# Experts-in stage: routing steps laid between the gate quads, one-hots split between VectorE and ScalarE

**Trace summary.** The page is one execution under the profiler, slowest core; times in us unless marked ns, Lnnn a source line. Parts: engine busy times, 40 slices in busy tenths (PEclk is TensorE's granted clock), DMA queues, the critical chain, the costliest instruction groups (busy, mean ns, idle before and its releaser), DMA issues. The chain is left out here.

```text
span 5029.7 us, 57753 instructions
## 1 busy us (share of the span) xinstructions
PE 4327.7 (86%) x21725; PEld 3581.8 (71%) x21725; DVE 3500.4 (70%) x5910; ACT 1431.3 (28%) x1806; POOL 1512.1 (30%) x844
## 2 busy tenths in 40 slices
PE   4987888578898898979999955998898978899997
PEld 1951688577777776768888745977776767788886
DVE  2468565426869696858888733179696876788887
ACT  1230100122343342422222231233342424222222
POOL 0000111000212122257777600002212221677774
PEclk8988999789999999989999977999999989999999
DMA  3235100124675757598888601355757666888885
GB/s 124 67 124 195 51 1 1 34 101 168 209 231 195 231 194 238 174 316 289 291 291 289 229 19 50 129 179 197 230 195 240 204 229 201 311 287 291 291 292 176
DMA packets 435029, 951.03 MB, mean 189 GB/s; under 512 B 32608, under 2 KB 185440, under 8 KB 429408
## 3 DMA queue, kind: packets, MB, share of 16 engines
q1 hardware_dynamic: 188000, 534.59, 31.9%
q0 software_dynamic: 73728, 268.47, 15.3%
q10 hardware_dynamic: 173056, 144.72, 8.6%
HBM read 794.56 MB, written 153.09 MB: 188 GB/s over the span
## 5 line engine op out<-in xcount | busy, mean ns | idle before, releaser
L578 PE MATMUL p1ups<-hi,p1uwhi 128*128 128x512 f32 x1024 | 429.5, 419 | 96.1 <-DVE p1uwlo L667 95.9
L578 PE MATMUL p0ups<-hi,p0uwhi 128*128 128x512 f32 x1024 | 429.0, 419 | 95.6 <-DVE p0uwlo L667 95.5
L657 POOL DMA_INDIRECT p1uring<-in_urows,p1eidx x128 | 186.5, 1457 | 924.8 <-DVE p1ew L763 692.1
L657 POOL DMA_INDIRECT p0uring<-in_urows,p0eidx x128 | 184.9, 1445 | 927.1 <-DVE p0ew L763 694.5
L877 PE MATMUL p1vps<-p1vwhi,p1vvhi 128*128 128x512 f32 x1024 | 399.4, 390 | 32.3 <-DVE p1vwlo L841 32.3
L877 PE MATMUL p0vps<-p0vwhi,p0vvhi 128*128 128x512 f32 x1024 | 399.7, 390 | 30.0 <-DVE p0vwlo L841 30.0
L823 POOL TENSOR_TENSOR p1vvlo<-p1vraw,p1vvhi 128x1024 fp32r<-128x1024 f32 x128 | 360.9, 2820 | 190.5 <-ACT p1vvhi L809 190.4
L823 POOL TENSOR_TENSOR p0vvlo<-p0vraw,p0vvhi 128x1024 fp32r<-128x1024 f32 x128 | 355.6, 2778 | 196.1 <-ACT p0vvhi L809 196.1
L578 PE MATMUL p1ups<-lo,p1uwhi 128*128 128x512 f32 x1024 | 410.9, 401 | 0.0
L578 PE MATMUL p1ups<-hi,p1uwlo 128*128 128x512 f32 x1024 | 410.2, 401 | 0.0
L578 PE MATMUL p0ups<-hi,p0uwlo 128*128 128x512 f32 x1024 | 410.1, 400 | 0.0
(11 more groups left out here) (473 smaller groups left out, 10505.6 us busy)
## 6 DMA issues: line engine op xcount, KB each, us to landing
p0uraw<-in_u SPq DMA_DIRECT2D x128, 512.0 KB, 4.8
p0vraw<-in_vrows SPq DMA_DIRECT2D x128, 512.0 KB, 4.3
p1uraw<-in_u SPq DMA_DIRECT2D x128, 512.0 KB, 4.6
p1vraw<-in_vrows SPq DMA_DIRECT2D x128, 512.0 KB, 4.4
slab<-in_ada_w SPq DMA_DIRECT2D x24, 2048.0 KB, 8.5
a_scratch<-p0ua_out ACTq DMA_DIRECT2D x128, 256.0 KB, 4.1
g_scratch<-p0ug ACTq DMA_DIRECT2D x16, 2048.0 KB, 13.9
p0vga<-g_scratch SPq DMA_DIRECT2D x128, 256.0 KB, 4.3
```

The costliest lines, as they stand in the source:

```text
L578: mm = nc.tensor.matmul(psums[b % 4][:], x[:, b % 3, c * P:(c + 1) * P], y[:, c, S_CTX:T], start=c == 0 and n == 0, stop=c == NC - 1 and n ...
L657: nc.gpsimd.indirect_dma_start(out=ring[:, n % RING, :], out_offset=None, in_=table, in_offset=bass.IndirectOffsetOnAxis(ap=eidx[:, n:n + ...
```

**Timings so far.**

| | us |
|---|---|
| median of 3 runs | 5035.61 (5035.25 to 5037.48) |
| the profiled execution | 5031.5 |
| its span | 5029.7 |
| PE busy in the span | 4327.7 (86%) |
| DVE busy | 3500.4 (70%) |
| ACT busy | 1431.3 (28%) |
| POOL busy | 1512.1 (30%) |
| matmuls of one experts-in stage, first to last start (layer 0) | 1164.4 to 2152.4 |

**Computes.**

```python
def peer(h, wq, k1, k2, u_tab, v_tab):
    q = (x @ wq).reshape(t, PEER_HEADS, 2, PEER_DK).astype(F32)
    s1 = jnp.einsum('thd,hnd->thn', q[:, :, 0], k1.astype(F32))
    s2 = jnp.einsum('thd,hnd->thn', q[:, :, 1], k2.astype(F32))
    v1, i1 = lax.top_k(s1, PEER_TOPK)
    v2, i2 = lax.top_k(s2, PEER_TOPK)
    cand = (v1[..., :, None] + v2[..., None, :]).reshape(t, PEER_HEADS, PEER_TOPK * PEER_TOPK)
    cidx = (i1[..., :, None] * PEER_KEYS + i2[..., None, :]).reshape(t, PEER_HEADS, PEER_TOPK * PEER_TOPK)
    sv, si = lax.top_k(cand, PEER_TOPK)
    eidx = jnp.take_along_axis(cidx, si, axis=-1)
    gates = jax.nn.softmax(sv, axis=-1).astype(h.dtype)
    ...
        act = jax.nn.gelu(jnp.einsum('phkd,pd->phk', u_tab[eb], xb))
        return jnp.einsum('phk,phkd->pd', gb * act, v_tab[eb])
```

**Patch.** Routing is cut into 21 steps a tile, laid evenly over the blocks; from block 32 on, the 32 quads of a tile are spread over 23 blocks while the next tile is routed. Both one-hots are made on VectorE in one comparison of four tokens each, and ScalarE multiplies one of them by its gate, a token at a time. `g` is kept in two halves of 64 tokens, each stored by four DMAs, one a block. `raw` has two buffers for three, the one-hots three for two, the quads' products have two PSUM banks of their own and the block products two for four. The splits run one block further ahead, and dots are two a block only in the last 32 blocks.

```diff
-PRE = 16
-PER = (P - PRE) // DEC_TILES
-ROUTE = [1] + [PRE + PER * k for k in range(DEC_TILES)]
-FIRST_QUADS = 13
-QUADS = 3
+WIN = 23
+W0 = 32
+SCORES = [1, 15] + [W0 + WIN * k for k in range(DEC_TILES - 1)]
+WINDOWS = [W0 + WIN * k for k in range(DEC_TILES)]
+def quad_plan():
+    plan = [[] for _ in range(P)]
+    for k, w in enumerate(WINDOWS):
+        for q in range(NQ):
+            plan[w + q * WIN // NQ].append(k * NQ + q)
+    return plan
+def route_plan(n_tasks):
+    plan = [[] for _ in range(P)]
+    for k, s in enumerate(SCORES):
+        span = (12, 11)[k] if k < 2 else WIN - 6
+        for i in range(n_tasks):
+            plan[s + 2 + i * span // n_tasks].append((k, i))
+    return plan
+def dot_plan():
+    plan, n = [[] for _ in range(P)], 0
+    for b in range(W0, P):
+        for _ in range(2 if b >= P - (PAIRS - (P - W0)) else 1):
+            plan[b].append(n)
+            n += 1
...
-        raw = sb("raw", [P, 3, D])
+        raw = sb("raw", [P, 2, D])
-        oh1, oh2 = sb("oh1", [P, 2, QUAD, P]), sb("oh2", [P, 2, QUAD, P])
-        g = sb("g", [P, P, P])
+        oh1, oh2 = sb("oh1", [P, 3, QUAD, P]), sb("oh2", [P, 3, QUAD, P])
+        g = [sb(f"g{j}", [P, P, HALF_TOK]) for j in range(2)]
-        psums = [es.enter_context(nc.psum_tensor(f"{tag}ps{j}", [P, S_DEC], F32)) for j in range(4)]
+        psums = [es.enter_context(nc.psum_tensor(f"{tag}ps{j}", [P, S_DEC], F32)) for j in range(2)]
+        pairs_ps = [es.enter_context(nc.psum_tensor(f"{tag}pair{k}", [P, QUAD, P], F32)) for k in range(2)]
...
+            def gated_one_hots(n):
+                if n < NQUADS:
+                    k, t0 = n // NQ, n % NQ * QUAD
+                    act.wait_ge(far, n + 1)
+                    for e in range(QUAD):
+                        last = nc.scalar.mul(oh2[:, n % 3, e, :], oh2[:, n % 3, e, :], tops[:, k % 2, 2, t0 + e:t0 + e + 1])
+                    last.then_inc(one2, 1)
+            def store_half(h, s):
+                i0, t0 = s * (P // STORES), h * HALF_TOK
+                act.wait_ge(taken, (h + 1) * HALF_QUADS)
+                act.dma_start(g_dram[i0:i0 + P // STORES, :, t0:t0 + HALF_TOK].rearrange("i p t -> p i t"),
+                              g[h % 2][:, i0:i0 + P // STORES]).then_inc(g_stored, 16)
...
+            for b in range(P + 1):
+                if b:
+                    finish(b - 1)
                 if b + 2 < P:
                     split_hi(b + 2)
+                if b:
+                    store(b - 1)
...
+                for h, s in halves_due[:1]:
+                    store_half(h, s)
+                del halves_due[:1]
+                for n in quads[b]:
+                    gated_one_hots(n + 1)
+                    take(n)
+                    if n % HALF_QUADS == HALF_QUADS - 1:
+                        halves_due += [(n // HALF_QUADS, s) for s in range(STORES)]
...
-            def one_hots(k, q):
-                v.tensor_tensor(oh1[:, j], iota.unsqueeze(1).to_broadcast([P, QUAD, P]),
-                                tops[:, 1, t0:t0 + QUAD].unsqueeze(2).to_broadcast([P, QUAD, P]), ALU.is_equal).then_inc(one1, 1)
-                for e in range(QUAD):
-                    last = v.tensor_scalar(oh2[:, j, e, :], iota, tops[:, 0, t0 + e:t0 + e + 1], tops[:, 2, t0 + e:t0 + e + 1],
-                                           ALU.is_equal, ALU.mult)
+            def plain_one_hots(n):
+                    for oh, row, sem in ((oh2, 0, far), (oh1, 1, one1)):
+                        v.tensor_tensor(oh[:, n % 3], iota.unsqueeze(1).to_broadcast([P, QUAD, P]),
+                                        tops[:, k % 2, row, t0:t0 + QUAD].unsqueeze(2).to_broadcast([P, QUAD, P]), ALU.is_equal).then_inc(sem, 1)
...
             for b in range(P):
+                if b + 2 < P:
+                    split_lo(b + 2)
+                for n in quads[b]:
+                    plain_one_hots(n + 2)
+                for k, i in routes[b]:
+                    route(k, i)
```

More of the change, by code:

```diff
@@ L454 @@
 NQ = P // QUAD
+DEC_TILES = S_DEC // P
+NQUADS = NQ * DEC_TILES
+HALF_QUADS = NQ // 2
+HALF_TOK = P // 2
 STORES = 4
-DEC_TILES = S_DEC // P
-PRE = 16
-PER = (P - PRE) // DEC_TILES
-ROUTE = [1] + [PRE + PER * k for k in range(DEC_TILES)]
-FIRST_QUADS = 13
-QUADS = 3
+WIN = 23
+W0 = 32
+SCORES = [1, 15] + [W0 + WIN * k for k in range(DEC_TILES - 1)]
+WINDOWS = [W0 + WIN * k for k in range(DEC_TILES)]
 PAIRS = P
 RING = 3
+def quad_plan():
[17 more added lines that the diff above has]
+            n += 1
+    assert n == PAIRS, n
+    return plan
 def experts_in_stage(nc, m, tag, d, l, hi, lo, q_dram, a_dram, g_dram, x_dram, eidx, ew, eg):
     sm = Sems(nc, tag)
-    raw_full, stored, row_full = ([sm(f"{x}{j}") for j in range(n)] for x, n in (("raw_full", 3), ("stored", 2), ("row_full", RING)))
+    raw_full, stored, row_full = ([sm(f"{x}{j}") for j in range(n)] for x, n in (("raw_full", 2), ("stored", 2), ("row_full", RING)))
     hi_done, lo_done, mm_done, act_done = (sm(x) for x in ("hi_done", "lo_done", "mm_done", "act_done"))
@@ L473, in experts_in_stage @@
                         "t_taken", "g_stored"))
-    one1, one2, made, taken, steps, cand_used = (sm(x) for x in ("one1", "one2", "made", "taken", "steps", "cand_used"))
+    one1, far, one2, made, taken, steps, cand_used = (sm(x) for x in ("one1", "far", "one2", "made", "taken", "steps", "cand_used"))
     h_turned, h_taken, listed, dot_done, gelu_done, weighed = (
@@ L489, in experts_in_stage @@
         keys = cand[:].rearrange("p h (n k) -> p (h n) k", k=P)
+        idx = cand[:, 0, :].bitcast(U32).rearrange("p (n a) -> p n a", a=TOPK)
         rest = sb("rest", [P, 2, 2 * P])
-        val, idx, idxf = sb("val", [P, NSC, TOPK]), sb("idx", [P, NSC, TOPK], U32), sb("idxf", [P, NSC, TOPK])
-        sv, si = sb("sv", [P, PEER_HEADS, TOPK]), sb("si", [P, PEER_HEADS, TOPK], U32)
-        pick = sb("pick", [P, 2, P], U32)
+        val, idxf = sb("val", [P, NSC, TOPK]), sb("idxf", [P, NSC, TOPK])
+        pick = val[:].rearrange("p n a -> p (n a)").bitcast(U32).rearrange("p (w n) -> p w n", w=2)
         pickf = rest[:, 0, :].rearrange("p (w n) -> p w n", w=2)
         rows = sb("rows", [P, 2, P])
+        si = rows[:, 0, :].bitcast(U32).rearrange("p (h k) -> p h k", h=PEER_HEADS)
+        sv = rows[:, 1, :].rearrange("p (h k) -> p h k", h=PEER_HEADS)
         ex, gate = sb("ex", [P, PEER_HEADS, TOPK]), sb("gate", [P, PEER_HEADS, TOPK])
         den, rden = sb("den", [P, PEER_HEADS]), sb("rden", [P, PEER_HEADS])
-        tops = sb("tops", [P, 3, P])
-        oh1, oh2 = sb("oh1", [P, 2, QUAD, P]), sb("oh2", [P, 2, QUAD, P])
-        g = sb("g", [P, P, P])
+        tops = sb("tops", [P, 2, 3, P])
+        oh1, oh2 = sb("oh1", [P, 3, QUAD, P]), sb("oh2", [P, 3, QUAD, P])
+        g = [sb(f"g{j}", [P, P, HALF_TOK]) for j in range(2)]
         ring = sb("ring", [P, RING, D])
-        psums = [es.enter_context(nc.psum_tensor(f"{tag}ps{j}", [P, S_DEC], F32)) for j in range(4)]
+        psums = [es.enter_context(nc.psum_tensor(f"{tag}ps{j}", [P, S_DEC], F32)) for j in range(2)]
+        pairs_ps = [es.enter_context(nc.psum_tensor(f"{tag}pair{k}", [P, QUAD, P], F32)) for k in range(2)]
         bank = [es.enter_context(nc.psum_tensor(f"{tag}bank{k}", [P, QUAD, P], F32)) for k in range(4)]
@@ L505, in experts_in_stage @@
         block = es.enter_context(nc.Block())
[L507 to L521, removed]
+        quads, routes, dots = quad_plan(), route_plan(21), dot_plan()
         @block.sync
@@ L527, in load, with load_keys @@
             def load(b):
[L528 to L532, removed]
+                if b >= 2:
+                    sp.wait_ge(lo_done, b - 1)
+                sp.dma_start(raw[:, b % 2], d["u"][l][b]).then_inc(raw_full[b % 2], 16)
+            def load_keys(k):
                 if k:
@@ L535, in load_scores, with load_q @@
                 sp.dma_start(keys, d["keys"][l]).then_inc(keys_full, 16)
+            def load_q(k):
                 if k:
@@ L542, in _ @@
             load(0)
-            load_scores(0)
             load(1)
+            load_keys(0)
+            load_q(0)
             for b in range(2, P):
                 load(b)
-                k, r = place(b)
-                if r == 12 and k < DEC_TILES:
-                    load_scores(k + 1)
+                for k in range(1, DEC_TILES + 1):
+                    if b == SCORES[k - 1] + 6:
+                        load_q(k)
+                    if b == SCORES[k] - (0 if k < 3 else 3):
+                        load_keys(k)
         @block.tensor
@@ L556, in _, with quad @@
             mm.then_inc(h_turned, 1)
-            def quad(k, q):
-                n = (k - 1) * NQ + q
+            def quad(n):
                 pe.wait_ge(one1, n + 1)
@@ L564, in quad @@
                 for e in range(QUAD):
-                    mm = nc.tensor.matmul(bank[q % 2][:, e, :], oh1[:, q % 2, e, :], oh2[:, q % 2, e, :], start=True, stop=True)
```

(223 more changed lines are left out.)

2 lines of the change are left out of this document (1 added, 1 removed).

**Outcome.** The kernel now needs 3.8% less time.

| | us |
|---|---|
| before | 5035.9 (5035.25 to 5037.48) |
| after, median of 4 | 4846.4 (4839.16 to 4854.47) |
| ratio, 95% interval | 0.9624 (0.9607 to 0.964) |
| the profiled execution of after, its span | 4839.16, 4837.4 |
| busy in the span: PE, DVE, ACT | 4282.9, 3377.1, 1704.4 |

The time fell by 189.5 us. The experts-in stage's matmuls take 88.9 us less in layer 0 and 89.5 in layer 1 (987.6 to 898.1), and the gap behind each stage is 6.5 and 8.2 us shorter. That is 193 us, against 192.3 between the two spans. The experts-out matmuls are unchanged (698.9 and 698.4).

A forecast was written before the change was run, and what follows sets the result against it. No engine was taken to bound the whole experts-in stage: TensorE bounds quad blocks, VectorE and ScalarE's queue the others. 90 us regained less 20 for stores nets 70 a stage, 140 in all: 5035.6 - 140 = about 4895 us, range 4800 to 5020.

The forecast's parts named there:

- the time that TensorE would regain: Experts-in stage: of 116 us TensorE idle, some 90 would go, including the slow-clocked matmuls that follow each gap.
- The 20 us charged for the stores: Experts-in stage: sixteen more holds of ScalarE's queue, some 7 us each, 112 us, mostly inside its slack; 20 us charged.
- VectorE 54 us lighter: Experts-in stage: 512 comparisons with gate (142.3 us) replaced by 128 wide ones (88.5 us), leaving VectorE about 734 us.
- ScalarE at 505 us: Experts-in stage: ScalarE, busy 365 us, gets 512 scalings of 270 ns, 140 us, giving about 505 us.
- The strongest way to the other side: Experts-in store blocks: 32 holds keep 7 us, ScalarE falls behind, 136 us lost against 90 regained; 5128 us; slower 0.14.

**Why the prediction was right in kind and short in size.**

**The cause.** The kernel became faster because VectorE's work, and the stores of `g`, no longer come in bunches that make TensorE wait. Before, TensorE waited 86.1 us in the layer-0 experts-in stage, its first 92 us left out, for VectorE's low parts of the table blocks: some 45 us in the blocks into which routing was bunched, and some 41 right behind the stores of `g`, 33 of them where ScalarE, held at its DMA queue, copied the next tile's scores late and VectorE sat idle for them. After, TensorE waits 2.9 us for low parts and 35 us for one-hots. That even routing is needed is shown: when the routing of the changed kernel was bunched again, into 8 blocks a tile instead of 17 and with nothing else changed, the kernel took 4988.4 us instead of 4846.4, and 142 of the 189.5 us went. What the smaller stores at other places gave was not tried by itself.

**4895 us predicted, 4846.4 measured.** Direction right, and the time lies in the range of 4800 to 5020. The gain was put at 70 us a stage and was 95.

**The term that was mis-sized** is the time that TensorE would regain, put at "some 90" of the 114 to 116 us that it was idle, clock included. With the stores of `g` in runs of 512 instead of 256 bytes the changed kernel took 4802.4 us, so without the cost of the short runs the change would have brought some 116 us a stage (half of 5033.7 - 4802.4, both timed on one chip). Net of that cost, the idle time in the layer-0 stage fell by 64 us, the matmuls' busy time by 22, and the gap behind the stage by 6.5 to 8.2. The prediction had counted the clock's part inside the 90, and the gap behind the stage not at all. It also took the stores for a cost that could only rise; those of the kernel before stood in front of 41 us of TensorE's waits, which went.

**The 20 us charged for the stores** were about right in size: the long runs saved 38 to 44 us, or 19 to 22 a stage. The way was half right. Each of the 16 added stores was to hold ScalarE's queue for some 7 us, 112 in all. Issues on that queue of more than 1.5 us, summed over the layer-0 stage from the timeline, came to 97.3 us in 15 issues before and to 49.7 us in 11 after, though the stores went from 16 to 32. A store of half the size lands in a median of 9.1 us instead of 13.9. But the holds that stayed do reach TensorE, as the prediction had it, by a ScalarE that falls behind: of the 14.0 us that TensorE waits for quads without a shown releaser, 13.6 are five waits that end 1.4 to 2.0 us behind a hold. This is the longest (timelines of ScalarE and TensorE: start us, us, idle time before it):

```profile
1886.96 7.86 ACTq L659 DMA_DIRECT2D a_scratch<-p0ua_out  x1
1895.36 1.27 ACT L635 ACTIVATE p0uoh<-p0uoh,p0utops 128x128 f32<-128x128 f32 x4 [7.49 <-issue]
1896.73 0.55 PE L589 MATMUL p0upair<-p0uoh 128*128 128x128 f32 x1 [5.43 <-issue]
```

With the long runs the holds came to 30.4 us and those waits to 5.0. Three of the five waits and 10.8 of the 13.6 us lie late in the stage, from 1880 us on, in windows in which the DMA engines are busy 0.96 and 1.00 of the time.

**VectorE 54 us lighter, ScalarE at 505 us.** Measured 727 us for VectorE (734 predicted) and 502 for ScalarE. The totals were right, ScalarE's by luck: a scaling took 392 ns and not 270, and the 512 of them 163.5 us of the engine and not 140, while its groups of instructions overlap by some 38 us instead of 16. They hardly matter: with the old one-hots put back into the changed kernel, it took 4858.6 us, 12 us more; with the new ones put into the old schedule, it took 5054.3 us, 17 more than before, as there VectorE's saved time fell in blocks that TensorE already filled. Why it was slower, and not only no faster, is not settled.

**The strongest way to the other side**, 5128 us with every store in arrears, did not come about: 11 issues of 160 held for more than 1.5 us, and the waits of TensorE that stand behind them came to 14 us in the layer-0 stage, not 136.

**Not settled.** How the gain divides between the even routing and the stores of `g` in halves at other places was not tried. By the program, without the second half the quads of the next tile would have to wait for the stores of the last, so the even placement needs both. The move of the doubled dots to the last 32 blocks, the third one-hot buffer and the new sharing of the PSUM banks were not tried alone either. The bunched run is denser than the old schedule and loses part of its time through ScalarE's wait at the exp, which the old schedule hardly had, so its 142 us is no exact share. The two blocks of split look-ahead are not part of the gain: with one block the changed kernel took 4840.1 us.

**What to carry to other kernels.**

Between engines with in-order queues, sum each one's work per block, not per stage: where one of them exceeds the bottleneck engine for more blocks than there are buffers, the bottleneck engine waits, however idle the other is elsewhere (142 us for the same routing in 8 blocks a tile instead of 17). Count an engine's DMA issues as its work too, and look at what stands behind them: a hold of 8.7 us in front of one copy became a wait of 10.9 us two engines on. Level the work first, and only then take work off: the same exchange of one-hots was worth 12 us in one schedule and cost 17 in the other. Running one producer further ahead gave nothing in the changed kernel, and cost 196 us in the old one, where another product of the same engine was needed sooner and stood behind it.

**What was not expected of the hardware.**

One block more of look-ahead in the old kernel cost 196 us (5232.6 us), without one instruction more. Twice as many stores of half the size, laid at other places of the stage, held ScalarE's DMA issue for half as long (49.7 us instead of 97.3). The 144.73 MB of ScalarE's queue took 10.6% of the DMA engines' span with the stores of `g` in runs of 256 bytes and 9.2% with runs of 512, and the kernel took 38 to 44 us more with the short ones.
